# Splitting the low halves of the output weights over two engines, giving queries and keys three banks, and moving three pieces of work in the order of ScalarE and VectorE

## The diff under test

Five pieces. Every second output weight, from the sixth of each layer on, gets its low half from VectorE and not from GpSimd, VectorE making it ahead of the output that it then evicts. Memory queries and keys of layer 0 go round three banks. Layer 0's memory values are evicted by ScalarE ahead of its first exponential, both banks before their readers are told. In layer 1 VectorE multiplies the gain into the first kv weight after the normed activations, and into the second after both low halves of these; ScalarE scales the first four tiles for the queries ahead of the second high half; and TensorE starts the kv product with the first low half, waiting for the second at k = 4. At the start ScalarE multiplies the gain into the third input weight in place of VectorE. (Cut: the naming of the new semaphore `wu_g_act`.)

```diff
@@ -55,7 +55,7 @@
 GAINED_BY_ACT = list(range(J_G0 + 1, J_O0, 2))
 GAINED = list(range(J_Q0, J_M0)) + list(range(J_G0, J_O0, 2)) + [J_KV, J_KV + 1]
 
-LOW_BY_DVE = list(range(J_Q0 + 3, J_G0, 2))
+LOW_BY_DVE = list(range(J_Q0 + 3, J_G0, 2)) + list(range(J_O0 + 1 + AHEAD, J_M1, 2)) + list(range(J_O1 + 1 + AHEAD, J_END, 2))
 
 
 ATT0 = [("sm", 0)] + [("m", h) for h in range(NMH)]
...
@@ -320,7 +320,11 @@
 
         def bank_of(p):
 
-            return U[2] if p == P_Q0 + 1 else m.bank[p % 2]
+            return (U[1], U[2], U[0])[p % 3] if p < P_M0 + NMH else m.bank[p % 2]
+
+        def in_bank_ahead(p):
+
+            return p - 3 if p < P_M0 + NMH else p - 2 if p != P_M0 + NMH + 1 else p - 4
 
         def full(eng, p):
 
...
@@ -556,18 +560,18 @@
                 mm(SS[:, 0:n], m.ones[:, :], m.sqt[(KT - 1) % 2][:, 0:n], start=False, stop=True).then_inc(ss_done, 1)
 
             def bank_free(p):
-                if p < 2:
+                if p < 3:
                     pe.wait_ge(uc_ready, STEPS - 2 + p)
                 else:
-                    pe.wait_ge(emptied[p % 2], p // 2)
-                    if p == 3:
-                        pe.wait_ge(uc_ready, STEPS)
+                    full(pe, in_bank_ahead(p))
 
             def item(j, p, lo, hi, n, o=0):
 
                 bank_free(p)
                 low_ready(pe, j)
                 for k in range(KT):
+                    if j == J_KV and k == 4:
+                        pe.wait_ge(n_lo[KVN], 2)
                     s = j % SLOTS
                     for q, (a, b) in enumerate(((m.w_hi, hi), (m.w_hi, lo), (m.w_lo, hi))):
                         last = mm(bank_of(p)[:, 0:n], a[s][:, k, :], b[:, k, o:o + n], start=(k == 0 and q == 0), stop=(k == KT - 1 and q == 2))
...
@@ -772,7 +776,7 @@
                 if t == 0:
                     over_residual(0)
 
-            pe.wait_ge(n_lo[KVN], 2)
+            pe.wait_ge(n_lo[KVN], 1)
             for i in range(2):
                 item(J_KV + i, P_KV + i, m.kvn_lo, m.kvn_hi, NF)
             pe.wait_ge(n_lo[X1N], 1)
...
@@ -806,7 +810,14 @@
                 f(m.x_hi[c % 2][:, half(h), 0:n], m.x_raw[c % 2][:, half(h), 0:n], ACT.Copy).then_inc(x_hi, 1)
 
             def input_weights(i):
-                act.wait_ge(wu_g, i + 1)
+                if i == 2:
+                    w_loaded(act, i)
+                    for k in range(KT):
+                        last = f(m.w_raw[i][:, k, :], m.w_raw[i][:, k, :], ACT.Copy, scale=prm(k, R_G))
+                    last.then_inc(wu_g_act, 1)
+                    act.wait_ge(wu_g_act, 1)
+                else:
+                    act.wait_ge(wu_g, i + 1 - (i > 2))
                 f(m.w_hi[i][:, :, :], m.w_raw[i][:, :, :], ACT.Copy).then_inc(wu_hi, 1)
 
             def weights(j):
...
@@ -888,9 +899,10 @@
                     if l == 0:
                         act.wait_ge(r_ready, SS_MEM)
                     p = (P_M0, P_M1)[l] + NMH + b
-                    f(m.V[:, b, :], m.bank[p % 2][:, :], ACT.Copy, scale=m.rm[:, M + b:M + b + 1] if l == 0 else 1.0).then_inc(mv_ev, 1)
-                    act.wait_ge(mv_ev, 2 * l + b + 1)
-                    act.sem_inc(emptied[p % 2], 1)
+                    f(m.V[:, b, :], m.bank[p % 2][:, :], ACT.Copy, scale=m.rm[:, M + b:M + b + 1] if l == 0 else 1.0).then_inc(emptied[p % 2], 1)
+                for b in range(2):
+                    full(act, (P_M0, P_M1)[l] + NMH + b)
+                act.sem_inc(mv_ev, 2)
 
             def result(j, p, dst, scale=1.0):
                 arrived(act, j)
...
@@ -1028,8 +1040,8 @@
             roots(END)
             for t in range(8):
                 weights(J_M0 + t + AHEAD)
+            memory_values(0)
             exponential(0, 0)
-            memory_values(0)
             gate_phase(0)
             root_table()
             for n in range(KT):
...
@@ -1043,10 +1055,12 @@
                 if t == 1:
                     rms(SS_X1, m.rs[1][:, 0:NF])
                 if t in (3, 4):
-                    normed_high(KVN, m.kvn_hi, m.kvn_raw, t - 3)
-                if t in (4, 5):
-                    for k in range(4 * t - 16, 4 * t - 12):
+                    if t == 3:
+                        normed_high(KVN, m.kvn_hi, m.kvn_raw, 0)
+                    for k in range(4 * t - 12, 4 * t - 8):
                         f(m.x1n_raw[:, k, :], m.kvn_raw[:, k, W:NF], ACT.Copy, scale=prm(k, R_G + 1)).then_inc(n_raw[X1N], 1)
+                    if t == 3:
+                        normed_high(KVN, m.kvn_hi, m.kvn_raw, 1)
                 if t == 7:
                     memory_values(1)
                     act.wait_ge(n_raw[X1N], KT)
...
@@ -1227,7 +1241,7 @@
                 arrived(v, J_M0 + t)
                 if t == 0:
                     v.wait_ge(r_ready, SS_MEM)
-                tt(m.KT[:, t, :], m.bank[p % 2][:, 0:M], m.rm[:, 0:M], ALU.mult).then_inc(emptied[p % 2], 1)
+                tt(m.KT[:, t, :], bank_of(p)[:, 0:M], m.rm[:, 0:M], ALU.mult).then_inc(emptied[p % 2], 1)
                 full(v, p)
                 v.sem_inc(mk_ev, 1)
 
...
@@ -1371,6 +1385,9 @@
 
             def output(l, n):
                 p, w = (P_O0, P_O1)[l] + n, cols[l]
+                for t in range((NI * n - 1) // KT + 1 if n else 0, (NI * n + NI - 1) // KT + 1):
+                    if (J_O0, J_O1)[l] + t + AHEAD < (J_M1, J_END)[l]:
+                        weights((J_O0, J_O1)[l] + t + AHEAD)
                 arrived(v, (J_O0, J_O1)[l] + (NI * n + NI - 1) // KT)
                 if l == 0 and n == 0:
                     v.wait_ge(xres_ld, 16)
...
@@ -1406,7 +1423,6 @@
             v.wait_ge(x_hi, 2)
             low(m.x_lo[0][:, 6:8, :], m.x_raw[0][:, 6:8, :], m.x_hi[0][:, 6:8, :], x_lo0)
             inverse(1, m.rs[0][:, :])
-            gain(2)
             for n in range(END):
                 c, i = divmod(n, KT)
                 if i == 0 and 0 < c <= NPRE:
...
@@ -1461,15 +1477,15 @@
                         normed(MEM[1], m.mn_raw[1], m.mn_raw[1][:, k, :], R_MG + 1, m.rm[:, 0:M], k)
             inverse(SS_X1, m.rs[1][:, 0:NF])
             v.wait_ge(r_ready, SS_X1)
-            stream_gain(J_KV)
 
             for h in range(2):
                 tt(m.kvn_raw[:, half(h), :], m.x1[:, half(h), :], over_tiles(m.rs[1][:, 0:NF], half(h)), ALU.mult).then_inc(n_raw[KVN], 1)
-            stream_gain(J_KV + 1)
+            stream_gain(J_KV)
             for h in range(2):
                 v.wait_ge(n_hi[KVN], h + 1)
                 v.wait_ge(n_raw[X1N], 4 * h + 4)
                 low(m.kvn_lo[:, half(h), :], m.kvn_raw[:, half(h), :], m.kvn_hi[:, half(h), :], n_lo[KVN])
+            stream_gain(J_KV + 1)
             v.wait_ge(n_hi[X1N], 1)
             low(m.x1n_lo[:, :, :], m.x1n_raw[:, :, :], m.x1n_hi[:, :, :], n_lo[X1N])
             rotate(0, J_KV, P_KV, NF, 1.0, m.kT[:, :])
```

More of the change, by code:

```diff
@@ L291, in build @@
         sq_done, mem_tree, tree, tree_top, ss_done, rt_done, r_ready = (sem(n) for n in "sq_done mem_tree tree tree_top ss_done rt_done r_ready".split())
-        wu_g, wu_hi, wu_lo0, wu_lo, wu_lo_dve, x_hi, x_lo0, x_lo = (sem(n) for n in "wu_g wu_hi wu_lo0 wu_lo wu_lo_dve x_hi x_lo0 x_lo".split())
+        wu_g, wu_g_act, wu_hi, wu_lo0, wu_lo, wu_lo_dve, x_hi, x_lo0, x_lo = (sem(n) for n in "wu_g wu_g_act wu_hi wu_lo0 wu_lo wu_lo_dve x_hi x_lo0 x_lo".split())
         u_done, u_ev, conv0, conv, uc_ready, g_done, act_own, act_done, a2_ready, m1_ready, q2_ready, root_done, b_ready, scan_done, carried = (
```

## The program it belongs to

```python
def trunk(x, ...):
    for l in range(DEPTH):                       # 2 layers
        hn = rmsnorm(x, norm_g[l])
        u, g_main, q_mem, g_mem = split(hn @ w_in[l])
        if l < N_A:                              # layer 0: recurrence
            uc, cbuf = causal_conv(u, conv0[l], conv_w[l], conv_b[l])
            y, h_last = rglru(uc, h0[l], ...)
        else:                                    # layer 1: windowed attention
            kv = rmsnorm(x, kv_norm_g) @ w_kv
            ...
            y = sink_attend(rope(u), k_att, v_att, mask, sinks)
        om = mem_attend(q_mem, mem_k[l], mem_v[l])   # memory keys and values:
                                                     # rmsnorm(mem, mem_norm_g[l]) @ w_mem_kv[l]
        z = concat([y * silu(g_main), om * silu(g_mem)])
        x = x + z @ w_out[l]
    return rmsnorm(x, final_g), ...
```

## Where the time went without the edit

| | |
|---|---|
| time before, median of 3 | 618.92 us (618.4 to 619.51) |
| the profiled execution: own time | 618.67 us |
| its span in the trace, slowest core | 616.9 us |
| spans of the eight cores | 613.8 to 616.9 us |
| TensorE matmul busy | 584.8 us (95%) |
| GpSimd busy | 475.6 us (77%) |
| VectorE busy | 432.3 us (70%) |
| ScalarE busy | 413.5 us (67%) |

### Its profile

One profiled execution on the slowest core, in us unless ns is written; L12 is line 12 of the kernel. 1 busy time (PEld: TensorE's weight loads), 2 busy tenths in 40 slices (PEclk: granted clock), 3 DMA queues, 4 the chain that ended last, 5 costly groups with the idle time before them and its releaser, 6 DMA issues.

```text
span 616.9 us, 9885 instructions; the slowest of 8 cores (613.8 to 616.9 us)
## 1 busy us (share of the span) xinstructions
PE 584.8 (95%) x3684; PEld 519.6 (84%) x3684; DVE 432.3 (70%) x658; ACT 413.5 (67%) x694; POOL 475.6 (77%) x408
## 2 busy tenths in 40 slices
PE   8989999999999899879799999999899999998994
PEld 7868888888888688778698999999799988888993
DVE  6998769989979999987577576502832568988113
ACT  5578998998998799972666555434745437776541
POOL 1799389699599489999954799998899924566492
PEclk9999999999999999989899999999989989999998
DMA  8800300300300422326525353536565533232402
GB/s 254 291 0 2 113 2 0 113 2 0 105 1 1 138 75 96 103 71 223 185 69 187 135 158 108 176 137 207 171 181 187 190 109 104 69 103 70 122 16 70
DMA packets 19296, 66.95 MB, mean 109 GB/s; under 512 B 2480, under 2 KB 4400, under 8 KB 18864
## 3 DMA queue, kind: packets, MB, share of 16 engines
q1 hardware_dynamic: 19248, 66.32, 32.8%
HBM read 62.86 MB, written 3.46 MB: 108 GB/s over the span
## 4 chain that ended last, share of the span: by engine, by line
PE 63%; DVE 15%; ACT 8%; POOL 7%; issue 5%; DMA 1%; DVEq 0%; SPq 0%; ACTq 0%; POOLq 0%
PE bank L573 21%; PE bank L484 18%; PE bank L729 14%; PE bank L536 4%; DVE w_raw L1083 1%; DVE uc L1174 1%; ACT P L923 1%; POOL m L1593 1%; PE bank L662 1%; POOL w_lo L1514 1%; POOL carry L1597 1%; POOL a L1575 1%; DVE rstd L1103 1%; PE bank L680 1%; DVE P L1283 1%
## 5 line engine op out<-in xcount | busy, mean ns | idle before, releaser
L1514 POOL TENSOR_TENSOR w_lo<-w_raw,w_hi 128x512 fp32r<-128x512 f32 x154 | 217.7, 1444 | 49.0 <-ACT w_hi L826 49.0
L484 PE MATMUL bank<-x_hi,w_hi 128*128 128x420 f32 (+1 forms) x312 | 114.4, 367 | 0.4 <-POOL w_lo L1500 0.3
L484 PE MATMUL bank<-x_hi,w_lo 128*128 128x420 f32 (+1 forms) x312 | 109.4, 351 | 0.0
L484 PE MATMUL bank<-x_lo,w_hi 128*128 128x420 f32 (+1 forms) x312 | 109.3, 350 | 0.0
L826 ACT ACTIVATE w_hi<-w_raw 128x1024 fp32r<-128x1024 f32 x82 | 84.6, 1049 | 24.7 <-DVE w_raw L1090 12.6
L1174 DVE SCALAR_TENSOR_TENSOR uc<-bank,prm,uc 128x416 f32<-128x416 f32 (+1 forms) x120 | 77.0, 641 | 5.2 <-ACT uc L856 2.4
L484 PEld LDWEIGHTS bank<-x_hi,w_hi 128*128 128x128 f32 x312 | 58.5, 188 | 23.6 <-issue 21.7
L1575 POOL TENSOR_TENSOR a<-aa 128x416 f32<-128x416 f32 (+1 forms) x40 | 39.7, 993 | 31.3 <-ACT bank L849 31.2
L842 ACT ACTIVATE thr<-bank,dvp 64x416 f32<-64x416 f32 (+1 forms) x80 | 48.0, 600 | 21.0 <-PE bank L536 20.2
L729 PE MATMUL bank<-z_hi,w_hi 128*128 128x388 f32 (+1 forms) x192 | 60.3, 314 | 0.6 <-POOL z_lo L1500 0.3
L484 PEld LDWEIGHTS bank<-x_lo,w_hi 128*128 128x128 f32 x312 | 58.6, 188 | 1.4 <-issue 0.5
(11 more groups left out here) (218 smaller groups left out, 1519.7 us busy)
## 6 DMA issues: line engine op xcount, KB each, us to landing
w_raw<-in_w SPq DMA_DIRECT2D x90, 512.0 KB, 3.4
x_raw<-in_x SPq DMA_DIRECT2D x8, 840.0 KB, 6.5
mn_raw<-in_mem_T SPq DMA_DIRECT2D x2, 1024.0 KB, 5.5
x_raw<-in_x SPq DMA_DIRECT2D x2, 784.0 KB, 5.4
x_res<-in_x_res SPq DMA_DIRECT2D x1, 1552.0 KB, 6.9
out_y<-y SPq DMA_DIRECT2D x4, 260.0 KB, 2.8
ks<-in_cache_k SPq DMA_DIRECT2D x2, 512.0 KB, 4.6
vs<-in_cache_v SPq DMA_DIRECT2D x2, 512.0 KB, 6.2
```

Source lines behind the costliest of these rows:

```text
L484: last = mm(U[n % 3][:, 0:w], a[i][:, k, :], b, start=(k == 0 and q == 0), stop=(k == KT - 1 and q == 2))
L1514: last = tt(m.w_lo[s][:, half(h), :], m.w_raw[s][:, half(h), :], m.w_hi[s][:, half(h), :].bitcast(F32), ALU.subtract)
```

## Forecast, written ahead of the run

TensorE was taken to bound the kernel, busy 584.8 of 616.9 us. Gates -2.9 (third bank included), kv product +1.8 and start -0.3 summed to -1.4 us, so 617.4 us, between 614.0 and 620.3.

## Measured

Run time went up by 0.85%.

The changed kernel took 624.12 and 625.0 us against 618.4 to 620.46 us before: 0.85% slower, a ratio of 1.0085 (95% interval 1.0052 to 1.0117), which is 5.3 us.

What follows compares the result with a forecast made beforehand.

Steps and rivals of the forecast that it cites:

- the output's low halves: Both output stages: low halves cause TensorE no gap, so moving some to VectorE is worth about nothing.
- Layer 0's gates: Layer 0's gates: value eviction ahead of the exponential frees the first bank at 299.5, not 302.4; gain about 2.9 us.
- Three banks: Layer 0's memory queries and keys: 2.19 us wait mostly moves to GpSimd's low half; about 1 us survives, counted in gates' gain.
- The kv product: Layer 1's kv product: its bank comes free only at 449 to 450, not about 447.7; loss about 1.8 us.
- The start: Start of the kernel: GpSimd's low halves bound it; about 0.3 us gained.
- its unfavourable case: Layer 1's kv bank comes free at 450.3 and layer 0's gates gain only 1.1 us; the kernel ends at 620.3 us.

## Looking back

### Why the prediction was wrong

**The main cause.** The kernel became 0.85% slower because VectorE, in layer 1's output, was to make a low half before it evicts. It waited 3.89 us for ScalarE to round that weight, the finished output sat in its bank, both banks were full, and TensorE stood still for 3.08 us and then lost 2.0 us more at its lower clock. With this piece alone on the kernel before, the kernel took 0.75% more; with the same low halves behind the eviction, the whole change took as long as the kernel before (ratio 1.0000, 0.9982 to 1.0018). Of the 5.4 us that layer 1's output lost, the order is 4.4; 1.0 stayed when it was turned round, nearly all of it a wait for a low half of GpSimd. Layer 0's output shows the same order at a smaller price, a gap of 0.55 us and 0.85 us in all. What the rest of the change gained up to layer 0's gates, 3.2 us, it lost again at the kv product, 3.25 us.

**The step that failed: the output's low halves were judged by TensorE's waits in the trace before.** The prediction said that in the output TensorE had no gap which low halves caused, so that moving some was worth about nothing. That GpSimd's relief brings nothing was right. But the move also puts an instruction, with a wait of its own, ahead of the evictions in VectorE's list, and the prediction never asked what that instruction waits for. Both numbers were in the trace before: the rounding of two weights ended at 581.84 us there, and the first eviction ran at 579.95 us. An instruction that needs the former and stands ahead of the latter delays it by 1.9 us plus its own 1.4 us, which is about the gap that came.

**Layer 0's gates: the place right, the size by luck.** The forecast had the eviction of the memory values ahead of the exponential, in a list of ScalarE that itself comes 1.1 us sooner because VectorE evicts the keys sooner; that was to free the first bank at 299.5 instead of 302.4, a gain of 2.9 us. The gates began at 299.20, 3.2 us sooner. The eviction's new place brought 2.0 us of it. ScalarE's list did come 1.3 us sooner (the rounding ahead of the eviction began at 297.52 instead of 298.81), but 1.25 us of that came from the start of the kernel and next to nothing from the keys.

**Three banks: right in kind, too hopeful in size.** With a third bank the gap was to move from a query's eviction to a low half of GpSimd, and about 1 us was to survive. The gap did move: 2.19 us for the eviction became 3.62 us for the low half, which GpSimd finishes at 271.83, sooner than before (273.11) only by about as much as the start. From the first query product to the first key product it was 24.63 us instead of 24.89, so 0.3 us survived.

**The kv product: right mechanism, half the size.** The prediction had the product wait for its bank, which ScalarE empties behind the rounding of the second kv weight, whose gain had moved behind both low halves; it put the loss at 1.8 us. The gap grew by 2.2 us, from 2.92 to 5.11, and the matmuls behind it took 14.24 us for 72 in place of 13.18, another 1.1. With the gains of the kv weights and the order around them put back as they were, the gap was 2.85 us and 3.4 us came back; with only the bank emptied earlier in ScalarE's list the product had no gap at all. The term was mis-sized because it left out the clock behind the gap.

**The start: right sign, too small.** It was put at 0.3 us, with GpSimd's low halves as the bound. But the first gate product of the recurrence waited for VectorE's convolution (1.61 us before, 0.84 us after); taking one weight's gain from VectorE let this come sooner, and the product began 1.25 us earlier. From the first matmul of the norm to it 22.2 us became 21.1 on every core of the two traces, so 1.1 us of that is no scatter of the start. The start, the third bank and the gates' eviction were not run alone; what each brought is read from the two traces.

**The sum.** The gains up to layer 0's gates came to 3.2 us; layer 0's output lost 0.85 us, the kv product 3.25 us and layer 1's output 5.4 us. (The forecast's own terms, -1.4 us on 618.92, make 617.5 and not 617.4 us.) The range reached to 620.3 us because its unfavourable case only had the kv product and the gates in it.

### What to carry to other kernels

When work moves to an idle engine, look at where it stands in that engine's list: ask what the moved instruction waits for, and what stands behind it that a full buffer needs. Evict first and make what is needed later afterwards; here the same low halves cost layer 1's output 5.4 us in one order and 1.0 us in the other. A gap of TensorE is to be priced with the slow matmuls that may follow it: 2.0 us here behind 3.08 us, none behind one gap of 3.63 us.

### What the runs showed of the hardware

Behind the gap of 3.08 us the granted clock was 0.50 from 584.6 to 588.6 us; behind one of 0.96 us, with the low halves behind the eviction, it stayed at 1.00. The Trainium skill ("TensorE: Matmul & The Clock Gate", section "What's actually happening") has an idle array fall to 1.2 GHz; the trace agrees, with 0.50 of full speed behind the longer of these two gaps. The length of a gap alone does not tell it here. With the kv product's bank emptied early, TensorE stood still for 3.63 us ahead of layer 0's memory keys, and the clock stayed at 1.00:

```profile
273.32 0.35 PE L577 MATMUL bank<-mn_hi,w_hi 128*128 128x256 f32 x1 [3.63 <-POOL w_lo L1531]
...
273.32:277.32 4.00, 4.00 (x33) 4.00 (x34) 2.80 (x3) 2.01 (x3) 4.00 (x5) 1.00 0.02 4
```

In layer 1's output of the changed kernel GpSimd's low half of one weight took 3.48 us (from 581.84) while VectorE made one of its own; in the kernel before, where VectorE only evicted, it took 2.5 us a weight (7.55 us for three). The Trainium skill ("SBUF — State Buffer", section "SBUF: two separate sides") says that an operation of VectorE with two inputs in SBUF and one of GpSimd that reads SBUF hold each other up; the trace agrees in kind, 1 us on this pair. So half the low halves on a second engine are not half the time: with them behind the eviction GpSimd's first weight took 3.52 us, and a wait of TensorE of 0.96 us for it came up where there had been none.
